# RWKV keys and wkv memories turned in whole 128x128 tiles

## What was changed

Keys: one side turns both heads of a pair at once, as a whole 128 x 128 tile (64 keys of each kind, two heads), four turns for a chunk. So that the halves of the result stand where the recurrence wants them, GpSimd writes `bkh` of the second head with its two kinds swapped, in 64-partition operations. ScalarE copies a chunk's keys in one copy of 128 x 512 in place of two of 128 x 256. Memories: the rows of `state_wkv` are loaded by four DMAs, so that two heads stand side by side on the free axis, and four whole-tile turns a side replace sixteen small matmuls. The sides are 19 in place of 24, and their loop steps move.

```diff
-        VALUES, KEYS, RVS, ENDS, MEMS = 1, 1 + NCH, 1 + 3 * NCH, 4 + 3 * NCH, 5 + 3 * NCH
+        VALUES, KEYS, RVS, ENDS, MEMS = 1, 1 + NCH, 1 + 2 * NCH, 4 + 2 * NCH, 5 + 2 * NCH
         NSIDE = MEMS + SB // 2
-        SIDE_AT = [*range(KEYS), *range(KEYS + 3, NSIDE + 3)]
+        SIDE_AT = [*range(KEYS), 9, 10, 11, 13, 14, 15, 16, 17, 19, 20, 21, 23, 24]
...
             elif k < RVS:
                 if k == KEYS:
                     pe.wait_ge(bkh_ready.sem, bkh_ready.by(L, 1))
-                c, q = (k - KEYS) // 2, (k - KEYS) % 2
                 for j in range(NJ):
-                    for kind in range(2):
-                        last = pe.matmul(b[PART[q ^ kind], j * NA:(j + 1) * NA], bkh[PART[q], j, c, kind, :],
-                                         ident[PART[q], PART[q]], start=True, stop=True)
+                    last = pe.transpose(b[:, j * P:(j + 1) * P],
+                                        bkh[:, j, k - KEYS, :, :].rearrange("p s t -> p (s t)"), ident[:, :])
...
                 for i in range(2):
-                    for j in range(NJ):
-                        for part in PART:
-                            at = (i * NJ + j) * NA
-                            last = pe.matmul(b[part, at:at + NA], wkv_rows[part, 2 * (k - MEMS) + i, j, :],
-                                             ident[part, part], start=True, stop=True)
+                    for jj in range(NJ // 2):
+                        at = (i * NJ // 2 + jj) * P
+                        last = pe.transpose(b[:, at:at + P], wkv_rows[:, 2 * (k - MEMS) + i, jj, :], ident[:, :])
...
-                c, q = (k - KEYS) // 2, (k - KEYS) % 2
-                last = act.activation(bkt[c][:, :, q, :], heads4(b), ACT.Copy)
+                last = act.activation(bkt[k - KEYS][:, :, :, :].rearrange("p j q n -> p (j q n)"), b[:, :], ACT.Copy)
...
-            pool.tensor_tensor(two(bkh[:, :, 0:NPC, :, :]), two(bk[:, :, 0:NPC, :, :]),
-                               bcast(dlast[:, :, 0:NPC].rearrange("p j (c o) -> p j c o", o=1), 3, 2 * CH), ALU.mult)
             for s in range(2):
-                last = pool.tensor_tensor(
-                    seqs(bkh[:, :, NPC, s, :]), seqs(bk[:, :, NPC, s, :]),
-                    bcast(dlast[:, :, NPC:NPC + SB].rearrange("p j (c o) -> p j c o", o=1), 3, ST), ALU.mult)
+                pool.tensor_tensor(bkh[PART[0], :, 0:NPC, s, :], bk[PART[0], :, 0:NPC, s, :],
+                                   bcast(dlast[PART[0], :, 0:NPC].rearrange("p j (c o) -> p j c o", o=1), 3, CH),
+                                   ALU.mult)
+                pool.tensor_tensor(bkh[PART[1], :, 0:NPC, s, :], bk[PART[1], :, 0:NPC, 1 - s, :],
+                                   bcast(dlast[PART[1], :, 0:NPC].rearrange("p j (c o) -> p j c o", o=1), 3, CH),
+                                   ALU.mult)
+                for q, part in enumerate(PART):
+                    last = pool.tensor_tensor(
+                        seqs(bkh[part, :, NPC, s, :]), seqs(bk[part, :, NPC, s ^ q, :]),
+                        bcast(dlast[part, :, NPC:NPC + SB].rearrange("p j (c o) -> p j c o", o=1), 3, ST), ALU.mult)
...
-            dma(wkv_rows[:, :, :, :].rearrange("p b j k -> p (b j) k"),
-                lay(I["state_wkv"]).rearrange("l b (j q) v k -> (q v) (l b j) k", q=2)).then_inc(wkv_in.sem, 16)
+            for a, part in enumerate(PART):
+                for q in range(2):
+                    src = lay(I["state_wkv"]).rearrange("l b (j h) v k -> v (l b j) h k", h=4)
+                    dma(wkv_rows[part, :, :, q * NA:(q + 1) * NA].rearrange("p b j k -> p (b j) k"),
+                        src[:, :, 2 * a + q, :]).then_inc(wkv_in.sem, 16)
```

More of the change, by code:

```diff
@@ L252, in hymba_kernel @@
         tail = area(6144, P, rows=(SB + 1) * NRW, of=ring)
-        wkv_rows = area(6144, SB, NJ, NA, of=ring)
+        wkv_rows = area(6144, SB, NJ // 2, P, of=ring)
         C0 = raw[:, :, :].rearrange("p h (b e) -> p h b e", b=SB)
@@ L378, in hymba_kernel @@
         x_copied = signal("x_copied", NSTEP)
-        side_mm = signal("side_mm", 24)
-        side_copied = signal("side_copied", 24)
+        side_mm = signal("side_mm", 19)
+        side_copied = signal("side_copied", 19)
         tail_out = signal("tail_out", 32)
         ends_left = signal("ends_left", 48)
-        wkv_in = signal("wkv_in", 16)
+        wkv_in = signal("wkv_in", 64)
         samples_mm = signal("samples_mm", 4)
@@ L644, in left_over @@
             last.then_inc(left_mm.sem, 1)
-        VALUES, KEYS, RVS, ENDS, MEMS = 1, 1 + NCH, 1 + 3 * NCH, 4 + 3 * NCH, 5 + 3 * NCH
+        VALUES, KEYS, RVS, ENDS, MEMS = 1, 1 + NCH, 1 + 2 * NCH, 4 + 2 * NCH, 5 + 2 * NCH
         NSIDE = MEMS + SB // 2
-        SIDE_AT = [*range(KEYS), *range(KEYS + 3, NSIDE + 3)]
+        SIDE_AT = [*range(KEYS), 9, 10, 11, 13, 14, 15, 16, 17, 19, 20, 21, 23, 24]
+        assert len(SIDE_AT) == NSIDE
         RV = ((0, 1), (2, 3), (NPC,))
@@ L688, in side @@
                 if k == MEMS:
-                    pe.wait_ge(wkv_in.sem, wkv_in.by(L, 16))
+                    pe.wait_ge(wkv_in.sem, wkv_in.by(L, 64))
                 for i in range(2):
-                    for j in range(NJ):
-                        for part in PART:
-                            at = (i * NJ + j) * NA
-                            last = pe.matmul(b[part, at:at + NA], wkv_rows[part, 2 * (k - MEMS) + i, j, :],
-                                             ident[part, part], start=True, stop=True)
+                    for jj in range(NJ // 2):
+                        at = (i * NJ // 2 + jj) * P
+                        last = pe.transpose(b[:, at:at + P], wkv_rows[:, 2 * (k - MEMS) + i, jj, :], ident[:, :])
             last.then_inc(side_mm.sem, 1)
```

## The computation

```python
def step(S, inp):
    r_t, w_t, k_t, v_t, kk_t, a_t = inp
    sa = jnp.einsum('bhvk,bhk->bhv', S, -kk_t)
    S = (S * w_t[:, :, None, :] + sa[..., None] * (kk_t * a_t)[:, :, None, :]
         + v_t[..., None] * k_t[:, :, None, :])
    return S, jnp.einsum('bhvk,bhk->bhv', S, r_t)

S_T, ys = lax.scan(step, wkv0.astype(f32), (tm(rh), tm(heads(decay)), tm(kh), tm(vh), tm(kk), tm(ah)))
```

## The kernel as it stood

| | before |
|---|---|
| median of 3 executions | 1550.63 us (1549.57 to 1556.33) |
| profiled execution, span | 1551.5 us |
| TensorE matmul busy | 1489.7 us (96%) |
| VectorE busy | 982.2 us (63%) |
| ScalarE busy | 696.5 us (45%) |
| GpSimd busy | 375.1 us (24%) |
| key sides on TensorE (L674), both layers | 320 passes of 218 ns, overlapping |
| memory sides on TensorE (L694), both layers | 256 passes of 218 ns, overlapping |
| load of `state_wkv`, from issue to landing | 8.3 us |

### Its profile

The page is one execution under the profiler, slowest core; times in us unless marked ns, Lnnn a source line. Parts: engine busy times, 40 slices in busy tenths (PEclk is TensorE's granted clock), DMA queues, the critical chain, the costliest instruction groups (busy, mean ns, idle before and its releaser), DMA issues.

```text
span 1551.5 us, 34978 instructions
## 1 busy us (share of the span) xinstructions
PE 1489.7 (96%) x13874; PEld 1434.4 (92%) x13874; DVE 982.2 (63%) x1571; ACT 696.5 (45%) x1198; POOL 375.1 (24%) x395
## 2 busy tenths in 40 slices
PE   7999998999889999999999999989988999999995
PEld 7999998999778999999999999989988789999995
DVE  4444445587276787776577775466944667877644
ACT  4333334755545543334343334367563355333332
POOL 4222472011241422221322221200142304222100
PEclk9999999999998999999999999999999799999998
DMA  8555542553123655444545545534430434545451
GB/s 216 149 149 149 165 149 69 136 137 96 32 60 91 167 157 154 137 148 136 169 138 147 149 149 164 149 96 109 109 85 3 120 86 143 170 138 164 144 163 34
DMA packets 318846, 198.89 MB, mean 128 GB/s; under 512 B 7696, under 2 KB 303664, under 8 KB 318736
## 3 DMA queue, kind: packets, MB, share of 16 engines
q1 hardware_dynamic: 315120, 190.69, 42.2%
q0 software_dynamic: 3616, 6.62, 2.0%
HBM read 188.50 MB, written 8.78 MB: 127 GB/s over the span
## 4 chain that ended last, share of the span: by engine, by line
PE 83%; DVE 8%; ACT 5%; DVEq 2%; issue 2%; DMA 0%; ACTq 0%; SPq 0%
PE bank L2047 23%; PE bank L2049 23%; PE bank L2048 23%; DVE wlo L2538 2%; PE bank L2134 1%; PE bank L630 1%; PE bank L725 1%; ACT whi L2337 1%; DVE rlo L2569 1%; PE bank L2139 1%; PE bank L455 1%; ACT z L1133 1%; PE bank L740 1%; PE bank L755 1%; PE bank L737 1%
## 5 line engine op out<-in xcount | busy, mean ns | idle before, releaser
L2337 ACT ACTIVATE whi<-raw 128x1024 fp32r<-128x1024 f32 x340 | 358.8, 1060 | 470.3 <-PE bank L2049 453.9
L2538 DVE TENSOR_TENSOR wlo<-raw,whi 128x1024 fp32r<-128x1024 f32 x340 | 421.7, 1244 | 228.5 <-ACT whi L2337 227.7
L2047 PE MATMUL bank<-rhi,whi 128*128 128x322 f32 x984 | 306.5, 311 | 0.0
L2049 PE MATMUL bank<-rhi,wlo 128*128 128x322 f32 x984 | 305.9, 311 | 0.0
L2048 PE MATMUL bank<-rlo,whi 128*128 128x322 f32 x984 | 304.8, 310 | 0.0
L2047 PE MATMUL bank<-xh,whi 128*128 128x320 f32 x912 | 285.3, 313 | 5.8 <-DVE xl L2712 3.5
L2048 PE MATMUL bank<-xl,whi 128*128 128x320 f32 x912 | 282.2, 309 | 0.0
L2049 PE MATMUL bank<-xh,wlo 128*128 128x320 f32 x912 | 282.2, 309 | 0.0
L2807 POOL TENSOR_TENSOR hl<-scratch,hh 128x320 f32 x88 | 146.8, 1668 | 496.4 <-DVE scratch L2659 379.7
L2047 PE MATMUL bank<-hh,whi 128*128 128x320 f32 (+1 forms) x704 | 218.4, 310 | 0.5 <-DVE wlo L2538 0.5
L2048 PE MATMUL bank<-hl,whi 128*128 128x320 f32 (+1 forms) x704 | 217.4, 309 | 0.0
(11 more groups left out here) (411 smaller groups left out, 1960.3 us busy)
## 6 DMA issues: line engine op xcount, KB each, us to landing
raw<-in_ffn_wg SPq DMA_DIRECT2D x88, 512.0 KB, 3.8
raw<-in_ffn_wu SPq DMA_DIRECT2D x88, 512.0 KB, 3.8
raw<-in_ffn_wd SPq DMA_DIRECT2D x88, 512.0 KB, 3.7
raw<-in_w_in SPq DMA_DIRECT2D x60, 512.0 KB, 3.8
raw<-in_w_out SPq DMA_DIRECT2D x16, 512.0 KB, 6.4
raw<-in_state_C SPq DMA_DIRECT2D x8, 512.0 KB, 6.2
out_s_C<-raw SPq DMA_DIRECT2D x8, 512.0 KB, 3.8
ring<-in_state_wkv POOLq DMA_DIRECT2D x2, 1024.0 KB, 8.3
```

The lines of the kernel that those rows point to most:

```text
L2047: pe.matmul(out, w_hi, hi, start=start, stop=False)
L2049: return pe.matmul(out, w_lo, hi, start=False, stop=stop)
L2337: act.activation(whi[:, slot, :], raw[:, slot, :], ACT.Copy).then_inc(hi_ready.sem, 1)
L2538: dve.tensor_tensor(wlo[:, slot, :], raw[:, slot, :], whi[:, slot, :].bitcast(F32), ALU.subtract).then_inc(lo_ready.sem, 1)
```

## Expected

TensorE was taken to pace most of the inversion loop. Per layer, 1.8 us of its saving plus 0.5 us from the masks made 2.3 us, about 5 us of 1550.6: 1546 us, range 1541.5 to 1550.5.

## Timing with the edit

The changed kernel took 1560.91 us (median of 14 executions, 1555.49 to 1567.66) against 1551.28 us before (14 executions, 1549.57 to 1557.27). The profiled execution of after has a span of 1562.2 us.

A forecast was written before the change was run, and what follows sets the result against it.

The forecast's parts named there:

- TensorE paces most of the time: Inversion loop of the mixers (about 395 to 466 us, again in layer 2): TensorE is busy 40.7 of 47 us.
- TensorE saves 4.4 us a layer: Key and memory sides in the inversion loop: whole-tile turns save 2.6 us on keys and 1.8 us on memories.
- 1.8 us a layer of that lies on the path: Inversion loop: of TensorE's saving, half the keys' (1.3 us) and 0.5 us of the memories' shorten the path.
- The keys finish four steps earlier, the first value mask moves ahead, 0.5 us a layer: Inversion loop: GpSimd's first value mask leaves VectorE's squares, the second partly takes its place; gain 0.5 us a layer.
- GpSimd's slower keys and the four loads are off the path: Ahead of the sides: key products grow from 3.61 to about 7 us, loads have over 30 us; no cost.
- The strongest way to the slower side: Inversion loop: non-overlapping turns, fuller steps, GpSimd holding VectorE: +1.5 us a layer, 1554 us; no chance of its own.

## Afterwards

### Why the prediction was wrong

**The main cause.** Forecast were 1546 us, about 5 us faster than before; the changed kernel took 1560.9 us, about 8 us slower. The prediction summed work at one clock; most of the loss is clock. Over all executions the change raised the clock lost by TensorE (span times one minus the mean granted clock) from 38.9 to 49.9 us, and at the fitted 0.78 us of span for each that makes 8.6 us; the mean spans differ by 8.3 us. Shown directly: 12 unused matmuls in one wait of the changed kernel (loop step 19) brought the clock behind it from 0.53 back to 1.00, and the loop of layer 1 from 95.4 to 88.3 us; 12 more at the loop's end took the head of the recurrence from 39.0 and 39.1 to 35.5 and 34.9 us. With both, the changed kernel took 1545.0 us in place of 1560.9 us. The kernel before, given the same matmuls, took 1545.9 us in place of 1551.3 us, but there the matmuls at the loop's end (2.05 us in waits of 1.09 and 0.74 us) also delay the loop, so that the two kernels end level overstates the clock's part.

**The smaller part is work.** Where the loops of the two kernels ran at the same mean clock (0.96), three of the kernel before took 86.9 to 87.5 us and four of the changed kernel 87.9 to 88.4 us. About 1 us a layer is therefore added by the work and its order, and not saved; of the 8.3 us that leaves about 6 us for the clock, an estimate from these loops. The likely source is GpSimd's first value mask, beside which VectorE, for which TensorE waits, lost 1.3 us in layer 1.

**How the change brings it about.** In layer 1, TensorE waits 3.55 us for VectorE at loop step 19 (2.82 us before), and 2.50 us in the last step (1.09 us before). The last wait grew for two reasons: the change leaves no side in the last two steps, and it turns the sides as whole tiles, which is quicker. With the sides in their old places, but turned as whole tiles, it was 1.91 us. In the changed kernel the clock is at 0.50 behind both waits, in both layers, for about 17 and 10 us and for 20 and 20 us; the kernel before had none and 16 us, and 14 and 7 us. Behind step 19 the changed kernel has whole-tile turns and float32 products with 512 columns, and there it stayed at 0.50 for 17 us while busy. With the memory sides' small matmuls put back alone (1554.7 us) it was back at full clock after 4 us, and with the sides in their old places alone (1552.9 us) after 3 us, and 7 us in layer 2. Both of these runs kept a fall of 17 to 21 us at the loop's end, and yet were 6 and 8 us faster than the changed kernel. So both places carry part of the loss, and their shares on average are not settled: the matmuls put into step 19 alone gave both kernels 4 us, which speaks for the loop's end, and these two runs speak for step 19.

Of TensorE's clock the Trainium skill, "TensorE: Matmul & The Clock Gate", Part 1, says that the low rate is the default and activity releases it, and that the check runs free of the kernel, so that the moment of a change moves from run to run. The traces agree with the second: in the kernel before, the same code had one fall in layer 2 and none in layer 1 behind step 19, and the fastest and slowest execution of the changed kernel, 12 us apart, had mean clocks of 0.972 and 0.964. With the first they agree in part: added matmuls brought the clock back, but 16.5 busy us of 18 did not. The section "HAM oscillation" of the same page of the Trainium skill says that a wait between bursts of matmuls, if it is long enough, makes the next burst start at the low rate. By that rule, the trace agrees, with 0.50 right behind the waits of 3.55 and 2.50 us; but the kernel before kept 1.00 behind a wait of 2.82 us, and both kernels fell to 0.50 at about 410 us with no wait over 0.42 us in the 4 us ahead.

**Point by point.**

- "TensorE paces most of the time": right for the stretch, but that is also why its clock decides the time. The stretch from 395 to 442 us, read for this step, had a mean clock of 0.93 already before the change, and the sum had no term for the clock. This is the term that failed most: put at nothing, it came to about 6 us by the traces and 8.6 us by the fit.
- "TensorE saves 4.4 us a layer": the mechanism was right. Ten key sides of 0.68 us became five of 0.66 us and four memory sides fell from 1.10 to 0.66 us, 5.3 us a layer from start to end. (The forecast's own rates, 0.88 and 0.4 us, give 0.48 us for a memory side and not 0.45 us, which changes the sum by 0.1 us.)
- "1.8 us a layer of that lies on the path": this step failed even without the clock. At the same mean clock of 0.96 the loop was about 1 us a layer longer than before. At least part of the saved time turned up as waiting: the two waits named above grew by 0.73 and 1.41 us in layer 1.
- "The keys finish four steps earlier, the first value mask moves ahead, 0.5 us a layer": the mask moved, but ran beside another VectorE operation, 1.35 us in place of 0.42 us, and the squares took 2.95 us in place of 2.57 us. A loss of 1.3 us in those rows of layer 1, not a gain. With the sides in their old places alone the mask started 1.4 us later; the first operation was back at 0.42 us, and another one, then beside the mask, took 1.55 us in place of 0.15 us. So the slowing goes with the mask.
- "GpSimd's slower keys and the four loads are off the path": right. The keys were ready at 402.1 us (forecast 401) and first read at 407.5 us; a load landed 5.1 us after its issue, some 30 us ahead of its use.
- The strongest way to the slower side, turns that can't overlap, fuller steps and slower GpSimd work that holds VectorE, +1.5 us a layer, 1554 us: right in sign, and near the 1 us a layer that the loop was longer at the same clock; which of the three it was is shown only for VectorE beside GpSimd's mask. It had no clock in it either, and so stopped short of 1560.9 us.

**What stays open.** Only one execution of each kernel has a trace, and falls shift between executions. How many happen at which place on average is not known. What brings the clock back behind step 19 is not separated either: the number of passes, their spacing, or that the changed kernel's sides are transposes. With one slope for all, both kernels with both fillers come out higher after taking out the clock (1525 us against 1520 us). In part that is because a us of clock lost at the head of the recurrence costs only about half a us; in the kernel before the added matmuls also lengthened the loops, to 91.3 and 90.3 us.

### What to carry to other kernels

Where TensorE runs short matmuls between waits for other engines, look at the granted clock in windows of a few us, in every layer, before counting what fewer passes save: small jobs in and behind the gaps may be what keeps the clock up or brings it back. Where the next step waits for another engine, a cheaper or moved job ahead of it gives longer waiting and not time: here the last wait of the loop grew from 1.09 to 2.50 us. And when useless work is put in as a test, look whether it fits the wait in both kernels. When a change of a few us is judged, compare the executions by their mean clock as well as by time: here the fastest and slowest execution of one kernel, 12 us apart, had mean clocks of 0.972 and 0.964.

### What the runs showed of the hardware that was not expected

- 12 unused matmuls (24 passes, 2.94 us) in one wait of each layer made either kernel 4 us faster by the medians; 12 more at the loop's end made the changed one another 10 to 12 us faster.
- TensorE stayed at a clock of 0.50 for 17 us while busy nearly all the time (16.5 of 18 us), in a stretch of few, wide passes (156 in 18 us); with 32 small passes a side in it, the clock returned after 3 to 4 us, once after 7 us.
- A fall needs no wait right ahead of it: in layer 1 of both kernels the clock went to 0.50 at about 410 and 428 us for 3 to 4 us, and TensorE's longest wait in the 4 us ahead of the first of them was 0.42 us.
- The same lost clock costs different times: about 0.8 us for each us lost in the loop, about half a us at the head of the recurrence.
- VectorE's product of two 128x1024 float32 inputs took 2.57 and 2.95 us beside a GpSimd operation of 64x1024, and another product of the same size 1.23 us without one. A product of 128x256 took 1.35 us beside such a GpSimd operation and 0.42 us without.
